# Seven products for eight: Strassen's recurrence on half of k in the up products of a SwiGLU FFN

### What does this kernel compute?

```python
D_MODEL = 2048; SEQ = 256; DEPTH = 2; D_FF = 5632

def swiglu(h, w_in, w_out):                       # w_in 2048 x 11264, w_out 5632 x 2048
    g, u = jnp.split(h @ w_in, 2, axis=-1)
    return (jax.nn.silu(g) * u) @ w_out

for layer in range(DEPTH):
    ...                                           # the mixer, added to x
    x = x + swiglu(rms_norm(x, ffn_norm[layer]), w_ffn_in[layer], w_ffn_out[layer])
```

### What does the change do?

In blocks 1 to 10 of each layer a weight group now holds two k tiles of the gate and the up half (1 MB, four 512-column parts). Eight groups make a block's up products. Four of them stay plain (24 matmuls). The other four treat the two halves of the tokens, the two k tiles and gate and up as a 2x2 by 2x2 product and form it by Winograd's form of Strassen's recurrence: seven products (21 matmuls) of sums of the tokens, made once for a layer, with sums of the weights, made for each group by VectorE. Hi and lo parts are then taken of seven weight tiles for four. The seven products of all four groups accumulate in seven PSUM banks; the plain groups accumulate in the last four banks; VectorE and ScalarE combine the banks into gate and up (`gu`). The down products take four groups of 24 matmuls; ScalarE copies their sums to `y`, and an adding DMA on GpSimd's queue adds `y` to `x`, where VectorE did it before. Weights of a group come by two DMAs into one of three buffers of 1 MB. The first tile in SBUF starts at a multiple of 2048 bytes, and the tiles of the FFN lie at multiples of 1 KB from it. The diff, cut to its core:

```diff
 LOWEST = -3.0e38
...
+
+BLOCKS = FB - 1
+GROUPS_UP = [("plain", 4), ("strassen", 0), ("strassen", 1), ("plain", 5),
+             ("plain", 6), ("strassen", 2), ("strassen", 3), ("plain", 7)]
+N_UP = len(GROUPS_UP)
+BLOCK_GROUPS = N_UP + GROUPS
+LAST_STRASSEN = max(g for g, (kind, _) in enumerate(GROUPS_UP) if kind == "strassen")
+HI_DONE = list(itertools.accumulate([2 if kind == "strassen" else 1 for kind, _ in GROUPS_UP] + [1] * GROUPS))
+STRASSEN_BEFORE = [sum(kind == "strassen" for kind, _ in GROUPS_UP[:g]) for g in range(N_UP)]
 
...
     with ctx:
-        place = [nc.sbuf_base + 31 - (nc.sbuf_base + 31) % 32]
...
-              for n, at in enumerate((at_mix + 4 * KB, at_mix + 20 * KB))]
-        fnorm = sb("fnorm", [P, D], at=at_mix + 12 * KB)
+        group_hi = [sb("g0_hi", [P, 4, W], F32R, at=hi_at), sb("g1_hi", [P, 7, W], F32R, at=bias_at),
+                    sb("g2_hi", [P, 7, W], F32R, at=hi_at + 16 * KB), sb("g3_hi", [P, 4, W], F32R, at=hi_at + 8 * KB)]
+        group_lo = [sb("g0_lo", [P, 4, W], F32R, at=lo_at), sb("g1_lo", [P, 7, W], F32R, at=bias_at + 14 * KB),
+                    sb("g2_lo", [P, 7, W], F32R, at=lo_at + 16 * KB), sb("g3_lo", [P, 4, W], F32R, at=lo_at + 8 * KB)]
...
                         load(r, s, w2, f * 4 + s % 2 * 2, s // 2 * W)
 
+                def load_group(f, g, first):
+
+                    dst = pair_raw[g % 3]
+                    parts = []
+                    for half in range(2):
+                        if g < N_UP:
+                            parts.append((dst[:, half:4:2, :], w1[:, 2 * GROUPS_UP[g][1]:2 * GROUPS_UP[g][1] + 2, bass.ds(f * W + half * D_FF, W)]))
+                        else:
+                            n = g - N_UP
+                            parts.append((dst[:, 2 * half:2 * half + 2, :],
+                                          w2[:, bass.ds(f * 4 + (2 * half - 4), 2), n * W:(n + 1) * W]))
+                    if first and g < 3:
+                        sp.wait_ge(lo_ready, RING * (base + 2) if g else RING * (base + 2) - 2)
+                    else:
+                        sp.wait_ge(group_lo_ready, f * BLOCK_GROUPS + (group_at(layer, 0) + g - 2))
+                    for part, src in parts:
+                        sp.dma_start(part, src).then_inc(pair_landed[g % 3], 16)
...
+            def add_y(f, layer, n):
+
+                pool.wait_ge(y_copied, (layer * BLOCKS + f) * GROUPS + n + 1)
+                pool.dma_start(x[:, :, n * W:(n + 1) * W], y[n % 2][:, :, :],
+                               accum_op=ALU.add).then_inc(y_landed[n % 2], 16)
...
+            def hi_group(f, layer, g, first, base):
+
+                free_group(f, layer, g, first, base)
+                src, dst = pair_raw[g % 3], group_hi[g % 4]
+                if g < N_UP and GROUPS_UP[g][0] == "strassen":
+                    n = 3 * (STRASSEN_BEFORE[g] - 4)
+                    act.wait_ge(sum_step, f * 12 + (layer * BLOCKS * 12 + n + 1))
+                    act.copy(dst[:, 0:4, :].rearrange("p s w -> p (s w)"),
+                             src[:, :, :].rearrange("p s w -> p (s w)")).then_inc(group_hi_ready, 1)
+                    act.wait_ge(sum_step, f * 12 + (layer * BLOCKS * 12 + n + 3))
+                    act.copy(dst[:, 4:7, :].rearrange("p s w -> p (s w)"),
+                             w_sum[:, :, :].rearrange("p s w -> p (s w)")).then_inc(group_hi_ready, 1)
+                else:
+                    act.wait_ge(pair_landed[g % 3], f * 128 + (32 * (group_at(layer, 0) // 3 + g // 3 + 1)))
+                    act.copy(dst[:, 0:4, :].rearrange("p s w -> p (s w)"),
+                             src[:, :, :].rearrange("p s w -> p (s w)")).then_inc(group_hi_ready, 1)
+
+            def copy_p1(f, layer):
+
+                act.wait_ge(group_used, f * BLOCK_GROUPS + (group_at(layer, 0) + LAST_STRASSEN + 1))
+                act.wait_ge(hid_turned, f + layer * (FB - 1))
+                act.copy(gu[:, 0, :], ps[:, 0, :]).then_inc(p1_copied, 1)
...
+                act.wait_ge(group_used, f * BLOCK_GROUPS + (group_at(layer, 0) + BLOCK_GROUPS + N_UP + n + 1))
+                act.copy(y[n % 2][:, :, :].rearrange("p t w -> p (t w)"), flat[n % 2]).then_inc(y_copied, 1)
...
+            def sum_group(f, layer, g):
+
+                b, w = pair_raw[g % 3], w_sum
+                n = 3 * (STRASSEN_BEFORE[g] - 4)
+                step = f * 12 + (layer * BLOCKS * 12 + n)
+                dve.wait_ge(pair_landed[g % 3], f * 128 + (32 * (group_at(layer, 0) // 3 + g // 3 + 1)))
+                dve.tensor_tensor(b[:, 1, :], b[:, 1, :], b[:, 0, :], ALU.subtract).then_inc(sum_step, 1)
+                dve.wait_ge(sum_step, step + 1)
+                dve.tensor_tensor(w[:, 0, :], b[:, 3, :], b[:, 1, :], ALU.subtract).then_inc(sum_step, 1)
+                dve.wait_ge(sum_step, step + 2)
+                dve.tensor_tensor(w[:, 1:3, :], b[:, 0:4:2, :], w[:, 0:1, :].broadcast_to([P, 2, W]),
+                                  ALU.subtract).then_inc(sum_step, 1)
...
+                dve.wait_ge(group_hi_ready, ready - 1 if strassen else ready)
+                ins = dve.tensor_tensor(lo_part[:, 0:4, :].rearrange("p s w -> p (s w)"),
+                                        src[:, :, :].rearrange("p s w -> p (s w)"),
+                                        hi_part[:, 0:4, :].rearrange("p s w -> p (s w)"), ALU.subtract)
+                if strassen:
+                    dve.wait_ge(group_hi_ready, ready)
+                    ins = dve.tensor_tensor(lo_part[:, 4:7, :].rearrange("p s w -> p (s w)"),
+                                            w_sum[:, :, :].rearrange("p s w -> p (s w)"),
+                                            hi_part[:, 4:7, :].rearrange("p s w -> p (s w)"), ALU.subtract)
+                ins.then_inc(group_lo_ready, 1)
...
+            def out_sums(f, layer):
+
+                step = f * 5 + 5 * (layer * BLOCKS - 1)
+                dve.wait_ge(p1_copied, f + layer * BLOCKS)
+                dve.tensor_tensor(u_mid[:, :], ps[:, 1, :], gu[:, 0, :], ALU.add).then_inc(out_step, 1)
+                dve.wait_ge(out_step, step + 1)
+                dve.tensor_tensor(gu[:, 1:3, :], ps[:, 2:4, :], u_mid[:, :].rearrange("p (o w) -> p o w", o=1).broadcast_to([P, 2, W]),
+                                  ALU.add).then_inc(out_step, 1)
+                dve.wait_ge(out_step, step + 2)
+                dve.tensor_tensor(gu[:, 3, :], ps[:, 3, :], gu[:, 1, :], ALU.add).then_inc(out_step, 1)
+
+            def out_parts(f, layer):
+
+                step = f * 5 + 5 * (layer * BLOCKS - 1)
+                dve.wait_ge(group_used, f * BLOCK_GROUPS + (group_at(layer, 0) + N_UP))
+                dve.wait_ge(out_step, step + 3)
+                for i in range(2):
+                    dve.tensor_tensor(gu[:, 2 * i:2 * i + 2, :], ps[:, 4 + 2 * i:6 + 2 * i, :], gu[:, 2 * i:2 * i + 2, :],
+                                      ALU.add).then_inc(out_step, 1)
...
+                def block(f, first, last):
+                    for g in range(3 if first else 0, 5):
+                        group(f, layer, g)
                     rows_lo(f - 1, layer, *hT[0])
-                    los(r + 2, 2, 6)
+                    for g in range(5, 10):
+                        group(f, layer, g)
+                    out_sums(f, layer)
+                    group(f, layer, 10)
+                    out_parts(f, layer)
+                    group(f, layer, 11)
                     hidden(f, layer, base)
                     if not last:
...
-                    for n in range(GROUPS):
-                        if n == 0:
-                            los(r + 2, 6, 8)
-                        elif n < GROUPS - 1 or not last:
-                            los(r + 3, 2 * n - 2, 2 * n)
-                        else:
-                            hT_los(f, layer, *hT[1])
-                            los(r + 3, 4, 6)
-                        dve.wait_ge(chunk_used, r * RING + (2 * RING + 2 * n + 2))
-                        add_group(n, SIDE[n % 2])
...
+            def product(bank, a_hi, a_lo, w_hi_part, w_lo_part, first, last):
+
+                for i, (a, w) in enumerate(((a_hi, w_hi_part), (a_hi, w_lo_part), (a_lo, w_hi_part))):
+                    ins = pe.matmul(bank, a, w, start=first and i == 0, stop=last and i == 2)
+                return ins
+
+            P1, P6, P7, P5, P2, P4, P3, C22 = (ps[:, i, :] for i in range(8))
+
+            def plain_group(g, first, last):
+
+                hi_part, lo_part = group_hi[g % 4], group_lo[g % 4]
+                for q in range(4):
+                    k = 2 * GROUPS_UP[g][1] + q // 2
+                    for t in range(NT):
+                        ts = slice(t * P, (t + 1) * P)
+                        bank = ((P2, P4), (P3, C22))[q % 2][t]
+                        ins = product(bank, xT_hi[:, k, ts], xT_lo[:, k, ts], hi_part[:, q, :], lo_part[:, q, :],
+                                      first and q < 2, last and q >= 2)
```

(215 more changed lines are left out.)

139 lines of the change are left out of this document (82 added, 57 removed).

### Where does the old version spend its time?

The page is one execution under the profiler, slowest core; times in us unless marked ns, Lnnn a source line. Parts: engine busy times, 40 slices in busy tenths (PEclk is TensorE's granted clock), DMA queues, the critical chain, the costliest instruction groups (busy, mean ns, idle before and its releaser), DMA issues.

```text
span 2099.6 us, 26580 instructions
## 1 busy us (share of the span) xinstructions
PE 2081.8 (99%) x9578; PEld 1724.5 (82%) x9578; DVE 1242.8 (59%) x1438; ACT 990.7 (47%) x1227; POOL 72.6 (3%) x136
## 2 busy tenths in 40 slices
PE   8999999999999999999999999999999999999998
PEld 6888888888888888888888887888888888888886
DVE  5656777655555655556557477655565655656555
ACT  6745655554444444444445466454443444434443
POOL 0000000100000000000000000100000000000000
PEclk9999999999999999999999999999999999999999
DMA  8755444877666766667655644767666666666662
GB/s 262 229 182 169 161 141 148 257 228 215 201 213 199 226 203 202 210 199 229 203 190 179 193 146 139 227 221 229 211 203 219 201 210 207 206 217 202 204 209 100
DMA packets 215416, 419.33 MB, mean 200 GB/s; under 512 B 15200, under 2 KB 20096, under 8 KB 215232
## 3 DMA queue, kind: packets, MB, share of 16 engines
q1 hardware_dynamic: 202832, 386.97, 57.4%
q0 software_dynamic: 8736, 27.27, 4.6%
q10 hardware_dynamic: 3792, 4.34, 0.8%
HBM read 401.10 MB, written 17.29 MB: 199 GB/s over the span
## 4 chain that ended last, share of the span: by engine, by line
PE 97%; DVE 1%; ACT 1%; DMA 0%; issue 0%; ACTq 0%; SPq 0%
PE ps L1230 93%; PE ps L1337 1%; ACT probs L674 1%; PE ps L1256 0%; PE ps L1537 0%; PE ps L1512 0%; DVE w_lo L746 0%; DMA x<-in_x 0%; DVE probs L1106 0%; PE ps L1373 0%; PE ps L1290 0%; PE ps L1350 0%; PE ps L1310 0%; PE ps L1525 0%; PE ps L1359 0%; PE ps L1297 0%
## 5 line engine op out<-in xcount | busy, mean ns | idle before, releaser
L746 DVE TENSOR_TENSOR w_lo<-raw,w_hi 128x1024 fp32r<-128x1024 f32 x728 | 868.5, 1221 | 534.4 <-ACT w_hi L383 532.8
L383 ACT ACTIVATE w_hi<-raw 128x1024 fp32r<-128x1024 f32 x728 | 758.4, 1059 | 826.4 <-PE ps L1230 593.5
L1230 PE MATMUL ps<-w_hi,xT_hi 128*128 128x512 f32 x1952 | 764.0, 391 | 1.1 <-DVE xT_lo L765 1.1
L1230 PE MATMUL ps<-w_hi,xT_lo 128*128 128x512 f32 x1952 | 761.0, 390 | 0.0
L1230 PE MATMUL ps<-w_lo,xT_hi 128*128 128x512 f32 x1952 | 761.0, 390 | 0.0
L1230 PEld LDWEIGHTS ps<-w_hi,xT_hi 128*128 128x128 f32 x1952 | 367.2, 188 | 77.9 <-DVE xT_lo L765 1.5
L1230 PEld LDWEIGHTS ps<-w_hi,xT_lo 128*128 128x128 f32 x1952 | 367.1, 188 | 76.5
L1230 PEld LDWEIGHTS ps<-w_lo,xT_hi 128*128 128x128 f32 x1952 | 367.3, 188 | 75.3
L1230 PE MATMUL ps<-w_lo,h0T_hi 128*128 128x512 f32 x640 | 252.3, 394 | 0.0
L1230 PE MATMUL ps<-w_hi,h0T_hi 128*128 128x512 f32 x640 | 251.1, 392 | 0.0
L1230 PE MATMUL ps<-w_hi,h0T_lo 128*128 128x512 f32 x640 | 248.6, 388 | 0.0
(11 more groups left out here) (183 smaller groups left out, 1015.2 us busy)
## 6 DMA issues: line engine op xcount, KB each, us to landing
raw<-in_w_ffn_in SPq DMA_DIRECT2D x352, 512.0 KB, 4.5
raw<-in_w_ffn_out SPq DMA_DIRECT2D x176, 512.0 KB, 4.3
raw<-in_w_ab_in SPq DMA_DIRECT2D x96, 512.0 KB, 4.6
raw<-in_w_qkv SPq DMA_DIRECT2D x40, 512.0 KB, 4.4
raw<-in_w_ab_out SPq DMA_DIRECT2D x32, 512.0 KB, 5.0
raw<-in_w_c_out SPq DMA_DIRECT2D x32, 512.0 KB, 4.7
hid_dram<-hid_blk POOLq DMA_DIRECT2D x20, 512.0 KB, 3.3
hid_rows<-hid_dram POOLq DMA_DIRECT2D x80, 128.0 KB, 5.0
```

Source lines behind the costliest of these rows:

```text
L383: act.activation(w_hi[:, s, :], raw[:, s % RAWS, :], ACT.Copy).then_inc(hi_ready, 1)
L746: dve.tensor_tensor(w_lo[:, s, :], raw[:, s % RAWS, :], w_hi[:, s, :], ALU.subtract).then_inc(lo_ready, 1)
L1230: ins = pe.matmul(banks[:, t, :], a[:, k0 + h, ts], w[:, s, h * W:(h + 1) * W], start=first and h == 0 and i == 0, stop=last and h == 1 an ...
```

### How fast was the old version?

| | before |
|---|---|
| median of 3 runs | 2100.82 us (2100.48 to 2101.2) |
| the profiled execution's own time | 2101.38 us |
| its span | 2099.6 us |
| TensorE busy | 2081.8 us (99%), 9578 matmuls |
| VectorE busy | 1242.8 us (59%) |
| ScalarE busy | 990.7 us (47%) |
| granted TensorE clock, mean | 0.999 |
| chain that ended last | PE 97%, of it the products' helper (L1230) 93% |
| DMA | 419.33 MB, mean 200 GB/s |

### Did it help?

Change in run time: -1.4%.

| | before | after |
|---|---|---|
| median, four runs each | 2101.01 us (2100.48 to 2101.94) | 2070.95 us (2069.78 to 2072.07) |
| ratio, 95% interval | | 0.9856 [0.9842, 0.9869] |
| span of the profiled execution | 2099.6 us | 2070.2 us |
| mean granted TensorE clock | 0.999 | 0.994 |

The kernel became 30 us faster. The 240 matmuls left out are worth 54 us at the pitch of before, so some 24 us, net, came back somewhere else.

A forecast was written before the change was run, and what follows sets the result against it. The prediction took TensorE to bound the kernel in steady FFN stretches: 2100.8 us before, less 54.4 for 240 matmuls left out, plus 6 given back at the edges, makes 2052 us, range 2015 to 2085.

The forecast's parts named there:

- same: Outcome for the whole kernel's time against before: chance 0.04, beside faster 0.87 and slower 0.09.
- TensorE bounds the FFN, so fewer matmuls are time saved, 54.4 us for 240: Steady FFN blocks: 12 of 288 matmuls fewer per block, 226.8 ns each, over 20 blocks, all on the path.
- VectorE goes from 38 to 54 us of a block of 62.6, ScalarE to 36: Steady blocks: splits, weight sums and bank combining load VectorE, still hidden with some 8 us spare; ScalarE rises from 27.
- Adding DMAs make the share of the DMA engines fuller, but fit: Per block: 2.1 MB of adding DMAs cost about 7 us, or 15 if an add counts twice, beside 42 of weights.
- The worst case: Adding DMAs occupy engines four times as long as plain ones; blocks DMA-bound at about 72 us, kernel 2235 us; slower: 0.09.
- The placement of tiles at multiples of 2048 bytes may shorten each matmul: All 9,000 large matmuls gain if placement closes part of a 13 ns gap; time falls towards 1960 us, chance one in six.
- the gap to 213 ns: Per large matmul: 13 ns between the 226.8 ns pitch and an estimated 213 ns for 512 columns at 2.4 GHz.
- The edges give back 2 to 5 us in each layer, 6 us in all: First groups of each layer's block 1: larger buffers, token sums and a filled pipe needed before TensorE can go on.

### Why was the prediction right in its direction and its range, and 19 us off in its size?

The measured time, 2070.95 us, lies in the range of 2015 to 2085 and 19 us above the 2052 predicted. The gain came from where the prediction put it, and the loss from where it did not look. Some luck is in the distance of only 19 us: down products that became shorter gave some 4 us which the prediction had not counted. Its chances did not fit its range either: if "same" means within 2% of before, 2059 us and more is the same time and the measured gain of 1.4% too, the range held such times up to 2085, and yet "same" was given 0.04.

- *TensorE bounds the FFN, so fewer matmuls are time saved, 54.4 us for 240.* Held. In steady stretches TensorE is busy all the time before and after, with 2112 and 2119 matmuls in 480 us. With the edges mended the kernel took 2046.05 us, 55 us under the time before; with an eighth product put back into each Strassen group of that kernel it took 2099.41. The main cause of the gain is the 240 matmuls left out, about 53 us by this pair, of which the edges took back some 25 us.
- *VectorE goes from 38 to 54 us of a block of 62.6, ScalarE to 36.* Held: 100 to 103 of 120 us for VectorE are 52 to 54 of 62.6, and 67 to 69 for ScalarE are 35 to 36.
- *Adding DMAs make the share of the DMA engines fuller, but fit.* Held: 0.65 became 0.86, and with the adds cut to 8 of 128 partitions, at a share of 0.70, the steady stretch did the same 531 matmuls in 120 us. That run was 6 us faster, by a single time, through the waits at the ends of blocks and layers, which the prediction had not counted. The worst case, an adding DMA that occupies the engines four times as long as a plain one and makes 2235 us, did not come: by an estimate from the queues an add took 5.3 to 5.8 us of all engines per MB, a weight load 3.0, about twice.
- *The placement of tiles at multiples of 2048 bytes may shorten each matmul, one chance in six.* The multiple of 2048 didn't: with the first tile back at a multiple of 32 bytes the kernel took 2074.39 us, in a range that overlaps that of the change, and did as many matmuls in 480 us. Most of the gap to 213 ns stayed. Only the down products became shorter, from 229 to 226.6 ns, worth some 4 us. Their hidden tile lies elsewhere in SBUF after the change, and VectorE no longer adds their sums to x from PSUM; which of the changes did it was not tried.
- *The edges give back 2 to 5 us in each layer, 6 us in all.* This is the step that failed. They gave back some 25 us: 2070.95 less the 2046.05 with both edges mended. The prediction looked at the start of block 1, at buffers, token sums and a pipe to be filled. TensorE waited for none of them. In block 1 the split of block 0's hidden tile stood in VectorE's and ScalarE's program ahead of weight group 5, and the tile's round trip through HBM ended 2 us before TensorE wanted that group, with 9 us of work still to do on the tile and the group. TensorE stood for 7.0 and 7.1 us, one in each layer; its clock fell to the lower level meanwhile and stayed there for 3.7 and 4.7 us more. With the split moved behind group 7 in that block alone, the kernel took 2052.61 us: 18.3 us for the place of two instructions. A further 6.6 us came back with one add to x put ahead of two weight splits at each layer's end.

The budget by engine was right to a few per cent and could not see this. At 85% of a block VectorE has slack on average; an engine that runs its instructions in order and waits for one late tile passes the wait on to all that is queued behind it, however early its inputs landed: VectorE stood idle for 11 us ahead of group 5, and the DMA engines stood idle too (share 0.00).

On the pitch, the steady stretches show 226.5 to 227.3 ns for a matmul of 512 columns, before and after, at a granted clock of 1.00, in an fp32r stream where each matmul has a weight load of its own. The Trainium skill (TensorE: Matmul & The Clock Gate, section "Wait — 56ns, not 53.3ns?") gives back-to-back matmuls of 512 columns as 215.7 ns at the full clock. The trace doesn't agree for this stream, and the measurement decides.

### What carries over to other kernels?

Price the steady state by engine, and then walk the first and the last iteration of each loop instruction by instruction: a wait that is free in the loop, as its input is a whole block old, can be the wait that everything queues behind in the first block. Where larger work items replace small ones, look for what each in-order engine now does ahead of the item that the bounding engine wants next. A stall of TensorE can cost more than its length, as its clock may fall with it: here 7 us cost some 9.

### What did the runs show of the hardware?

- After each of two idle times of 7 us, TensorE ran at a granted clock of 0.50, for 3.7 us in the first layer and 4.7 us in the second. In the first 3.5 us it did 8 matmuls where 15 fit, and each of the two idle times cost about two microseconds on top of seven, by the count of matmuls. With the wait of 3.3 us at the end of the first layer's FFN the clock fell as well and stayed at 0.50 until 1116.5 us, 6.2 us after TensorE went on, about 3 us lost for a wait of 3.3; with one of 3.7 us at the end of the second it didn't (1.00), nor with one of 3.0 us in the kernel whose adding DMAs were cut to 8 of 128 partitions.
- The down products, with the hidden tile stationary, started 229 ns apart in the kernel before and 226.6 ns after, at the same granted clock of 1.00, shapes and types. The change moved their tile in SBUF and took VectorE's adds from PSUM away; the start of the first tile made no difference, and the cause stays open.
- An adding DMA from SBUF to SBUF takes the engines longer than a plain weight load of the same size. In the steady first FFN (600 to 1080 us) the plain queue moved 97.15 MB at a share of 59.8%, 3.0 us of all engines per MB. The other queue, carries and adds, moved 23.20 MB at 24.5%; with the carries of before (7.34 MB at 5.3%) taken off, an add is about 5.8 us per MB, an estimate. With the adds cut to 8 of 128 partitions that queue moved 8.27 MB at 7.9%, and the difference gives 5.3. Whether the adding or the way from SBUF to SBUF costs this was not separated. The last line is of the kernel with the cut adds:

```profile
q1 hardware_dynamic: 50408, 97.15, 59.8%
q0 software_dynamic: 10560, 23.20, 24.5%
...
q0 software_dynamic: 3696, 8.27, 7.9%
```
